# Parameters in one array, x loaded first, LayerNorm in two fused passes, and the last spread on four banks of a two-block transformer kernel

**Profile.** The page is one execution under the profiler, slowest core; times in us unless marked ns, Lnnn a source line. Parts: engine busy times, 40 slices in busy tenths (PEclk is TensorE's granted clock), DMA queues, the critical chain, the costliest instruction groups (busy, mean ns, idle before and its releaser), DMA issues.

```text
span 3480.1 us, 38857 instructions
## 1 busy us (share of the span) xinstructions
PE 3145.2 (90%) x15042; PEld 2564.1 (74%) x15042; DVE 2319.6 (67%) x2149; ACT 1750.6 (50%) x1641; POOL 125.3 (4%) x28
## 2 busy tenths in 40 slices
PE   4888899979899799999897999996999999999996
PEld 3776788767678677777686876775777777777775
DVE  3866555666655555566554566765888887888886
ACT  2354344436344334454333444542767766767674
POOL 0100000110000100000000000000000000000000
PEclk9998999989899999999898999997999999999998
DMA  5433454533355444434454553333999999999995
GB/s 174 136 109 109 136 190 159 163 120 109 109 169 182 160 159 158 145 121 134 152 181 134 175 177 120 125 123 129 348 331 344 353 330 331 348 336 342 348 342 203
DMA packets 359172, 697.32 MB, mean 200 GB/s; under 512 B 20176, under 2 KB 25552, under 8 KB 358864
## 3 DMA queue, kind: packets, MB, share of 16 engines
q1 hardware_dynamic: 346160, 684.27, 57.7%
q10 hardware_dynamic: 12832, 10.55, 1.1%
HBM read 693.73 MB, written 1.05 MB: 200 GB/s over the span
## 4 chain that ended last, share of the span: by engine, by line
issue 99%; POOL 0%; DVE 0%; DVEq 0%; POOLq 0%
POOL rsqrt L2092 0%; POOLq L2090 0%; DVE x_residual L1922 0%; DVE x_residual L1919 0%; DVEq L1920 0%; DVEq L453 0%; DVE x_residual L1915 0%; DVEq L1917 0%; POOLq L2092 0%; POOLq L2089 0%; POOLq L2107 0%
## 5 line engine op out<-in xcount | busy, mean ns | idle before, releaser
L1366 DVE TENSOR_TENSOR weights_low<-weights_raw,weights_high 128x2048 fp32r<-128x2048 f32 x658 | 1490.6, 2270 | 557.9 <-ACT weights_high L1004 552.9
L1004 ACT ACTIVATE weights_high<-weights_raw 128x2048 fp32r<-128x2048 f32 x658 | 1248.2, 1899 | 659.7 <-PE banks L571 536.6
L569 PE MATMUL banks<-weights_high,h_transposed_high 128*128 128x512 f32 x2784 | 1118.8, 402 | 27.7 <-DVE weights_low L1366 15.2
L571 PE MATMUL banks<-weights_high,h_transposed_low 128*128 128x512 f32 x2784 | 1085.8, 390 | 0.0
L570 PE MATMUL banks<-weights_low,h_transposed_high 128*128 128x512 f32 x2784 | 1085.7, 390 | 0.0
L569 PEld LDWEIGHTS banks<-weights_high,h_transposed_high 128*128 128x128 f32 x2784 | 527.7, 190 | 163.7 <-issue 28.2
L570 PEld LDWEIGHTS banks<-weights_low,h_transposed_high 128*128 128x128 f32 x2784 | 528.2, 190 | 110.5 <-issue 8.6
L571 PEld LDWEIGHTS banks<-weights_high,h_transposed_low 128*128 128x128 f32 x2784 | 526.9, 189 | 110.7
L569 PE MATMUL banks<-weights_high,y_transposed_high 128*128 128x512 f32 x1096 | 439.6, 401 | 18.1 <-DVE y_transposed_low L1475 9.6
L570 PE MATMUL banks<-weights_low,y_transposed_high 128*128 128x512 f32 x1096 | 431.9, 394 | 0.0
L571 PE MATMUL banks<-weights_high,y_transposed_low 128*128 128x512 f32 x1096 | 431.5, 394 | 0.0
(11 more groups left out here) (306 smaller groups left out, 2117.9 us busy)
## 6 DMA issues: line engine op xcount, KB each, us to landing
weights_raw<-in_w_in_dram SPq DMA_DIRECT2D x152, 1024.0 KB, 5.0
weights_raw<-in_moe_w_gate_dram SPq DMA_DIRECT2D x114, 1024.0 KB, 6.7
weights_raw<-in_moe_w_up_dram SPq DMA_DIRECT2D x112, 1024.0 KB, 6.4
weights_raw<-in_moe_w_down_dram SPq DMA_DIRECT2D x112, 1024.0 KB, 6.8
weights_raw<-in_w_up_dram SPq DMA_DIRECT2D x32, 1024.0 KB, 5.6
weights_raw<-in_w_down_dram SPq DMA_DIRECT2D x32, 1024.0 KB, 5.0
weights_raw<-in_ffn_w_gate_dram SPq DMA_DIRECT2D x10, 1024.0 KB, 5.1
weights_raw<-in_ffn_w_up_dram SPq DMA_DIRECT2D x10, 1024.0 KB, 5.2
```

Source lines behind the costliest of these rows:

```text
L569: nc.tensor.matmul(out_of[t], lhs(0, k, t), high[:, k], start=begin, stop=False)
L571: mm = nc.tensor.matmul(out_of[t], lhs(1, k, t), high[:, k], start=False, stop=end)
L1004: nc.scalar.activation(tile_view(WH, h % SPLIT, tile), tile_view(raw, h % RAW, tile), ACT.Copy).then_inc(high_ready, 1)
L1366: v.tensor_tensor(tile_view(WL, h % SPLIT, tile), tile_view(raw, h % RAW, tile), tile_view(WH, h % SPLIT, tile).bitcast(F32), ALU.subtract ...
```

**Old kernel.**

| what | value |
|---|---|
| three runs | 3474.73 us median (3468.35 to 3480.09) |
| the profiled execution | 3481.83 us, its span 3480.1 us |
| busy share of the span | PE 90%, PEld 74%, DVE 67%, ACT 50%, POOL 4% |
| DMA | 697.32 MB, 200 GB/s over the span |

**Reference program.**

```python
cos, sin = rope_tables(positions, HEAD_DIM)         # used by q and k of the first block
lam = exp(sum(lp[0] * lp[1])) - exp(sum(lp[2] * lp[3])) + lam_init   # lp = a_lambda[i]
...
def layer_norm(x, g, b):                            # five times in the second block
    mu = mean(x, -1); var = mean(square(x - mu), -1)
    return (x - mu) * rsqrt(var + LN_EPS) * g + b
...
h = layer_norm(DN_ALPHA * h + mix, ln_mix_g[layer], ln_mix_b[layer])
ff = swiglu(h, ...) if layer % 2 == 0 else moe_swiglu(h, ...)
h = layer_norm(DN_ALPHA * h + ff, ln_ffn_g[layer], ln_ffn_b[layer])
```

**Patch.** All small parameters come in one array, laid out as SBUF holds them, and positions turned the same way. SP loads x ahead of the weights. ACT's queue carries the identity, the parameters, the other constants, lambda, positions; each waits on a semaphore of its own, and setup waits for identity, x and parameters alone. The angles (DVE) and sines and exponentials (ACT, DVE) become steps 2 and 3 of the first product. LayerNorm has two fused passes, of which the first is issued ahead of the wait for POOL; the two after `w_o_2` do the statistics of the first half of the columns in that product's last step. POOL's loop is written out, each power on the columns that are used. MERGED starts as ALPHA x X, `moe_add` is gone, and the last LayerNorm reads MERGED. The four spreads after the loop go to banks 0 to 3 without a wait between them. Each half of X is stored when its last pass is done.

ACT at the start of the program, before: the first of its loads, the last ones, and what it does with the tables (`in_..._dram` are the inputs; rows of the same kind are left out).

The diff, cut to its core (unchanged lines are left out; `PARAM` holds gains, head gains, SUBLN and sinks as views):

```diff
@@ -99,6 +99,15 @@
+def parameter_columns(inputs):
+    to_columns = lambda x: np.asarray(x).reshape(DEPTH, KD, P).transpose(2, 0, 1).reshape(P, -1)
+    to_all = lambda x: np.broadcast_to(np.asarray(x).reshape(1, -1), (P, np.asarray(x).size))
+    heads = [np.asarray(inputs[name]) for name in ("a_q_norm", "a_k_norm", "c_q_norm", "c_k_norm", "idx_k_norm")]
+    return np.concatenate([to_columns(inputs[name]) for name in ("attn_norm", "mlp_norm", "ple_norm")]
+                          + [to_all(np.stack(heads, 1))] + [to_all(inputs[name]) for name in ("a_subln", "swa_sinks_2", "a_lambda")], 1)
...
@@ -166,7 +175,7 @@
-                         beside={4: "qk_squares a", 5: "qk_sums a"}),
+                         beside={**({2: "angles", 3: "tables"} if l == 0 else {}), 4: "qk_squares a", 5: "qk_sums a"}),
...
@@ -222,8 +231,8 @@
-        products(product("resid", "w_o_2", l, 0, D, lhs="HT", alpha=ALPHA))
-        add("layer_norm", gain=("ln_mix_g_2", "ln_mix_b_2", l), n=2 * l + 1)
+        products(product("resid", "w_o_2", l, 0, D, lhs="HT", alpha=ALPHA, layer=l, beside={3: "ln_stats"}))
+        add("layer_norm", gain=("ln_mix_g_2", "ln_mix_b_2", l), n=2 * l + 1, half_done=True)
...
@@ -234,7 +243,6 @@
-            add("moe_add")
...
@@ -523,6 +535,7 @@
+            sp.dma_start(X[:], a["x"][0].rearrange("(t p) d -> p t d", p=P)).then_inc(x_in, 16)
...
@@ -547,9 +560,10 @@
-            sp.wait_ge(stage_done, barriers(len(stages)))
-            sp.dma_start(out[0].rearrange("(t p) d -> p t d", p=P), X[:]).then_inc(out_sem, 16)
-            sp.wait_ge(out_sem, 16)
+            for t in range(T):
+                sp.wait_ge(out_ready, t + 1)
+                sp.dma_start(out[0, t * P:(t + 1) * P], X[:, t]).then_inc(out_sem, 16)
+            sp.wait_ge(out_sem, 16 * T)
...
@@ -594,6 +608,10 @@
+            def setup(st):
+                pe.wait_ge(ident_in, 16)
+                pe.wait_ge(x_in, 16)
...
@@ -928,10 +946,11 @@
-                def spread(m, half, s):
-                    pe.wait_ge(spread_read, m * 4 + s + 1)
-                    nc.tensor.matmul(PS[:, 5, :], CHOICET[:, half, s // 2, :], YE[:, s % 2, :], start=True,
+                def spread(m, half, s, bank=5):
+                    if bank == 5:
+                        pe.wait_ge(spread_read, m * 4 + s + 1)
+                    nc.tensor.matmul(PS[:, bank, :], CHOICET[:, half, s // 2, :], YE[:, s % 2, :], start=True,
...
@@ -979,9 +998,9 @@
-                    spread(n_experts, 1, s)
-            run = dict(product=product, turn=turn, pairs=pairs, index=index, sticks=sticks, retention=retention,
+                    spread(n_experts, 1, s, bank=s)
+            run = dict(setup=setup, product=product, turn=turn, pairs=pairs, index=index, sticks=sticks, retention=retention,
...
@@ -1018,23 +1037,14 @@
-                k = 0
-                loads = [(CONST[:], a["shape_constants"])]
-                for i, (name, l) in enumerate([(m, l) for m in ("attn_norm", "mlp_norm", "ple_norm") for l in range(DEPTH)]):
-                    loads.append((GAINS[:, i], a[name][l].rearrange("(k p) -> p k", p=P)))
-                for i, name in enumerate(("a_q_norm", "a_k_norm", "c_q_norm", "c_k_norm", "idx_k_norm")):
-                    for l in range(DEPTH):
-                        loads.append((HG[:, l, i], a[name][l].partition_broadcast(P)))
-                for l in range(DEPTH):
-                    loads.append((SUBLN[:, l], a["a_subln"][l].partition_broadcast(P)))
-                    loads.append((SINK[:, l], a["swa_sinks_2"][l].partition_broadcast(P)))
-                    loads.append((LAMB[:, l], a["a_lambda"][l].rearrange("i d -> (i d)").partition_broadcast(P)
-                                  .rearrange("p (i d) -> p i d", i=4)))
-                loads.append((POSI[:], a["positions"][0].rearrange("(t p) -> p t", p=P)))
-                loads.append((X[:], a["x"][0].rearrange("(t p) d -> p t d", p=P)))
-                for dst, src in loads:
-                    act.dma_start(dst, src, allow_slow_non_contiguous=True).then_inc(const_in, 16)
-                assert len(loads) == N_LOADS, len(loads)
+                act.dma_start(C("ident"), a["shape_constants"][:, 0:P]).then_inc(ident_in, 16)
+                act.dma_start(PARAM[:], a["parameters"][:, 0:at[4]]).then_inc(param_in, 16)
+                act.dma_start(CONST[:, P:], a["shape_constants"][:, P:]).then_inc(const_in, 16)
+                act.dma_start(LAMB.rearrange("p l i d -> p (l i d)"), a["parameters"][:, at[4]:]).then_inc(const_in, 16)
+                act.dma_start(POSI[:], a["positions"]).then_inc(const_in, 16)
+                act.wait_ge(param_in, 16)
+            def tables():
...
@@ -1376,12 +1388,12 @@
-                rsqrts[0] += 1
+                rsqrts.append(n)
-                dve.wait_ge(rsqrt_ready, rsqrts[0])
+                dve.wait_ge(rsqrt_ready, len(rsqrts))
...
@@ -1414,11 +1426,14 @@
-                dve.wait_ge(const_in, 16 * N_LOADS)
-                pos = SQ
-                v.tensor_copy(pos[:], POSI[:])
-                dve.drain()
-                ang, n1, n2 = S1f[:, 0:64], S1f[:, 64:128], S1f[:, 128:192]
+                dve.wait_ge(param_in, 16)
+            def angles():
+                dve.wait_ge(const_in, 48)
+                pos = S0f[:, 704:704 + T]
+                v.tensor_copy(pos, POSI[:])
+                dve.drain()
+                ang, n1, n2 = S0f[:, 512:576], S0f[:, 576:640], S0f[:, 640:704]
...
@@ -1574,6 +1595,8 @@
+                if what == "ln_stats":
+                    ln_stats(0)
...
@@ -1900,26 +1923,33 @@
+            def ln_stats(h, x=X):
+                dve.drain()
+                for t in range(T):
+                    v.bn_stats(BST[:, t, h], x[:, t, h * NB:(h + 1) * NB])
-                for t in range(T):
-                    for h in range(2):
-                        v.bn_stats(BST[:, t, h], X[:, t, h * 512:(h + 1) * 512])
+                x = MERGED if st["n"] == 2 * DEPTH else X
+                if not st.get("half_done"):
+                    ln_stats(0, x)
+                ln_stats(1, x)
-                v.tensor_scalar(STAT[:, 0:T], MV[:, :, 1], LN_EPS - RMS_EPS, None, ALU.add)
-                rsqrt(T, 1)
+                v.tensor_scalar(STAT[:, 0:T], MV[:, :, 1], LN_EPS, None, ALU.add).then_inc(sums_ready, 1)
+                rsqrts.append(T)
+                dve.wait_ge(rows_in, 32 * (st["n"] + 1))
-                    v.tensor_scalar(X[:, t], X[:, t], MV[:, t, 0:1], RSTD[:, t:t + 1], ALU.subtract, ALU.mult)
-                dve.wait_ge(rows_in, 32 * (st["n"] + 1))
+                    v.scalar_tensor_tensor(out=X[:, t], in0=x[:, t], scalar=MV[:, t, 0:1], in1=S2[:, 0],
+                                           op0=ALU.subtract, op1=ALU.mult)
+                dve.wait_ge(rsqrt_ready, len(rsqrts))
-                    v.tensor_tensor(X[:, t], X[:, t], S2[:, 0], ALU.mult)
-                dve.drain()
-                for t in range(T):
-                    v.tensor_tensor(X[:, t], X[:, t], S2[:, 1], ALU.add)
+                    i = v.scalar_tensor_tensor(out=X[:, t], in0=X[:, t], scalar=RSTD[:, t:t + 1], in1=S2[:, 1],
+                                               op0=ALU.mult, op1=ALU.add)
+                    if st["n"] == 2 * DEPTH:
+                        i.then_inc(out_ready, 1)
...
@@ -1950,9 +1980,6 @@
-            def moe_add(st):
-                v.scalar_tensor_tensor(out=X[:], in0=X[:], scalar=ALPHA, in1=MERGED[:], op0=ALU.mult, op1=ALU.add)
...
@@ -1960,7 +1987,7 @@
-                v.memset(MERGED[:], 0.0)
+                v.tensor_scalar(MERGED[:], X[:], ALPHA, None, ALU.mult)
...
@@ -2069,13 +2096,13 @@
-                    spread(n_experts, s)
+                    spread(n_experts, s, bank=s)
-                       layer_norm=layer_norm, mlp=mlp, mlp_add=mlp_add, moe_add=moe_add,
+                       layer_norm=layer_norm, mlp=mlp, mlp_add=mlp_add,
...
@@ -2087,15 +2114,14 @@
-            with pool.Fori(0, rsqrts[0]) as i:
+            for i, n in enumerate(rsqrts):
-                nc.gpsimd.tensor_tensor(RSTD[:], STAT[:], MHALF[:], ALU.pow).then_inc(rsqrt_ready, 1)
+                nc.gpsimd.tensor_tensor(RSTD[:, 0:n], STAT[:, 0:n], MHALF[:, 0:n], ALU.pow).then_inc(rsqrt_ready, 1)
```

47 lines of the change are left out of this document (30 added, 17 removed).

**Predicted.** TensorE, busy 90% of the span, was taken as the bound, so only its stalls counted. The terms summed to 78.6 us of gain, taking the median 3474.7 us to 3396, range 3384 to 3412.

**After the run.** Faster: a run takes 2.2% less time than it did.

The changed kernel takes 3400.02 us (median of 4 runs, 3396.63 to 3402.11), beside 3474.07 us of the kernel before (4 runs, 3468.35 to 3480.09). The ratio is 0.9782, with a 95% interval of 0.9769 to 0.9796: faster by 70.9 to 80.3 us, 74.1 by the medians. The forecast was 3396 us and 78.6 us of gain. A second set of runs gave 0.9780 (0.9763 to 0.9797).

The account below looks back on a forecast made before the run.

Parts of the forecast that it names:

- start: Program start up to TensorE's first weight product: products start at 20.4 instead of 52.64 us, 32.2 us gained.
- tables beside products: Angles, sines and exponentials moved beside the first product: about 1.7 us comes back at that product's end.
- LayerNorms: Five LayerNorms with TensorE idle: 7.5 us gained in three, 8.7 in two mix ones, less 0.3, 39.6 us in all.
- final sum: Before the last LayerNorm: the 2.29 us addition goes, since MERGED starts as ALPHA times X, 2.3 us gained.
- last spread: Four product pairs and additions after the expert loop: four banks take 4.7 us against 10.4, 5.7 us gained.
- store: Program end: the last half store lands in 3.6 us instead of 4.1 for the whole, 0.5 us gained, bounds 0 and 1.5.
- rival 1: In each LayerNorm, POOL's power independent of width stays 5.43 us: 3.2 us more each, 16 in all, 3412 us; chance 0.12.
- The lock: In the LayerNorms, POOL and DVE reading SBUF at once might block each other; priced at 0 from one undisturbed overlap.
- rival 3: In each LayerNorm, POOL waits for the whole first pass: 0.5 us more each, 3398, or 5.5 each, 3423; chance 0.14.
- Router: MERGED set to ALPHA times X on a DVE idle during router products: cost 0, at most 2.29 us without that cover.
- Rivals 2, 4 and 5: Start held up, 3403 us, chance 0.08; expert loop losing DMA rate, 3536 at 300 GB/s, 0.02; gain lost elsewhere, 3475, 0.02.

**Why the prediction was right, and where it was not.**

**The total** came out as forecast: 78.6 us against 70.9 to 80.3. The terms that carry it, start and LayerNorms, came from the waits that the forecast named; that the sum fits so closely is in part luck. Term by term, in the first pair of profiles:

| term | forecast | measured |
|---|---|---|
| start | 32.2 | 33.3 |
| tables beside products | -1.7 | -0.8 |
| LayerNorms | 39.6 | 38.0 |
| final sum | 2.3 | 2.35 |
| last spread | 5.7 | 6.0 |
| store | 0.5 | 1.3 |
| sum | 78.6 | 80.2 |

The two executions differ by 79.7. Two things outside the sum cancel nearly, by luck: from the first product to the expert loop 5.7 us of lead went beside the LayerNorms' gain (2.7 and 3.5 in the two stretches at low clock, of which a little came back), and the loop was 5.3 us shorter. The second pair, 3458.8 and 3391.0, differs by 67.8. There the start gave 32.7, the first product took 1.4 of it, the LayerNorms, the final sum and the store gave the same, the spread 3.1; 6.3 us of lead went ahead of the loop, and the loop was 1.9 us longer. The medians differ by 74.1 and, in the second set, 77.9. What such stretches take is a term that the forecast didn't have, and it is another in each execution: in the run with half passes 3 us were won there over the first profile of before.

**The start** was right in size by two errors against each other. "x, now in that place, lands at about 11" was taken from a megabyte issued in the same moment as 1716 KB of constants (that these held it was not tried); x landed at 6.2, and at 6.0 in the two runs that issue the constants later, and the parameters set the first transpose, 8.38. "From transposes to the first high part took 4.44 us" missed the table load that used to lie in the setup: it took 6.56, of which 1.28 is that load and 1.04 the wait for tile 0. That tile 0 is the last to come was right (14.9, forecast 16.0), and from there the 4.38 us held exactly.

**The tables** cost 0.8 us in the first pair, at the place forecast, TensorE's wait for DVE at the end of the first product, 9.00 us in the earlier trace rows and now

```profile
103.39 1.12 PE L632 MATMUL banks<-constants,projected 128*128 128x128 f32 x4 [9.78 <-DVEq L467]
```

Over the same product 1.3 and 1.4 go in two more pairs of profiles, 2.0 with one bank and with wide powers, and 1.1 in the LayerNorms alone, which have no tables there. So the price is known to about 1 us only, around the 1.7 forecast; that the cover is real shows in the 13 us without it.

**LayerNorm**: three of 7.1 us and two of 8.45, less 0.2, since DVE's last residual update ahead of the first mix LayerNorm now starts 0.20 us behind TensorE's last product instead of 0.04: 38.0. The forecast's 7.9 and 6.7 us were 0.4 and 0.2 short, since a fused pass pair takes 2.48 (forecast 2.36) and four statistics 2.65 (old 2.47). The price of the 2-column power, left between 0.34 and 5.43, is 0.70; rival 1 is out.

**The lock** is where the reasoning was wrong without costing anything. "By that row there is no collision" held for POOL first only, and the first pass does delay POOL, which the prediction had named as a sign of being wrong. With DVE first POOL waits, as rival 3 had it, but for the first of the pass's two instructions and not for the whole pass; rival 3's 0.5 us in each LayerNorm didn't come, since 1.66 us still fit under the first pass of 2.48. The page named in the prediction, the Trainium skill, "SBUF — State Buffer", section "SBUF: two separate sides", agrees with the run with wide powers in that the second to come waits until the instruction of the first has ended, 0.96 us there. It disagrees with the same row in the other direction: DVE's next two-input instruction ran inside POOL's remaining 5.43 us without being held, 2.48 for the pair as without POOL.

**Last spread**: right in the first pair of profiles. But "TensorE had by then been interrupted twice" made a rule of one execution: with one bank the clock falls in two of five. So the 6.0 beside 5.7 is luck of that profile; in three of five executions four banks are worth 3.1 us, which the prediction gave only for a clock that is low with four banks too. (Its bound of 3.6 is 3.3 by its own terms, and its 4508 KB are 4509; neither moves the forecast.) **Router**: 0 held; MERGED is set in 1.22 us, and DVE then waits 9.42 us for the router's products. **Store**: inside its bounds, 1.3.

Rivals 2, 4 and 5 did not come: the first product starts earlier than forecast, the loop runs at 343 GB/s, and the gain stays.

**What to carry to other kernels.**

At a start, list what the first instruction of the bound engine waits for, down to the small loads and the issues of the engines in its barrier: here the gains, 24 KB inside the parameters, let the first transpose wait for 2 us after x had landed, and loading them apart from the rest brought nothing while 2 us of issuing stood behind them. A term taken from one execution, such as a low clock in a short stretch, should be priced at both levels. Where two profiles of one kernel differ by 20 us, trust differences between neighbouring rows, and let several runs judge the total.

**What was not expected of the hardware.**

- POOL's power takes, where it doesn't wait for DVE, 0.70 us for 2 columns, 1.64 for 8, 2.90 for 16 and 5.43 for 32, which is 0.16 us a column and about 0.4 fixed.
- POOL, when DVE is already in a two-input instruction, starts its work only about when that one ends (1.13 us behind 0.75, 1.66 behind 1.28, against 0.70 alone); afterwards both run at full speed.
- 24 KB of gains landed 2.7 us after issue as the first on its queue, and 5.7 us as the second behind 64 KB. 1 KB, issued last behind 2460 KB on its queue, landed 12 us after its issue.
- One kernel's expert loop, at a DMA share of 0.96 to 0.97, took 1016.9 us in one execution and 1031.6 in another; what makes the difference was not tried.
